# Attention exponentials 512 wide, per component, with a deeper lead of the score products

## What was changed

Each step is taken apart by component. There are now 2048 exponentials of 512 columns, each on a bank of its own of `pa` and `pb`; a score product waits for the exponential four products back, and it is issued three products ahead of the sums of its component. Sums wait for the exponential of their own component. The Fourier units are spread over the block away from the steps around the diagonal; VectorE's four parts are halved into eight, at the even steps 2 to 16. The sub-norm's root becomes one `pow` by -0.5 on GpSimd, once a block, between its copies of Q. Elsewhere only semaphore counts are doubled.

```diff
-                return sorted([0, opening] + [k for k in (7, 11, 15, 19, 23) if abs(k - opening) >= 3][:4])
+                free = [k for k in range(27) if not 4 * r - 2 <= k <= 4 * r + 1]
+                return [free[i * len(free) // 6] for i in range(6)]
...
-            def combine_places(r):
-
-                return {0: (4, 8, 12, 16), 1: (2, 8, 12, 16), 2: (2, 4, 6, 12)}.get(r, (2, 4, 6, 9))
+            def combine_places():
+
+                return range(2, 18, 2)
...
+                def rstd(m, copies=2 * len(blocks)):
+                    e.wait_ge(s_qp, copies)
+                    e.wait_ge(s_var, m + 1)
+                    e.tensor_tensor(out=ssb[:], in0=ssb[:], in1=mhalf[:], op=ALU.pow).then_inc(s_rstd, 1)
+
+                e.wait_ge(s_mhalf, 1)
                 for n, (h, r) in enumerate(blocks):
                     if n >= 2:
 
-                        e.wait_ge(s_qk, NT * (n - 1))
+                        e.wait_ge(s_qk, 2 * NT * (n - 1))
+                        if n >= 3:
+                            e.wait_ge(s_rstd, n - 2)
                         for c in range(2):
                             rows = slice(c * 64, c * 64 + 64)
                             e.tensor_copy(out=Qp[rows, n % 2, c, :], in_=QT[rows, h, r * 512:(r + 1) * 512]).then_inc(s_qp, 1)
+                        rstd(n - 2, 2 * (n + 1))
+                rstd(len(blocks) - 2)
+                rstd(len(blocks) - 1)
...
-                def qk(si):
+                def qk(u):
+
+                    si, c = divmod(u, 2)
                     n, h, r, kt = steps[si]
                     a = kt - 4 * r
 
                     wrong = {0: (0, 128, 0, 128), 1: (0, 256, 0, 0), 2: (256, 512, 1, 0), 3: (384, 512, 1, 0)}.get(a)
-                    ps = pa if si % 2 == 0 else pb
+                    ps = (pa if si % 2 == 0 else pb)[:, c * 512:(c + 1) * 512]
                     if kt == 0:
-                        e.wait_ge(s_qp, 2 * (n + 1))
-                    if si >= 2:
-                        e.wait_ge(s_exp, si - 1)
-                    for c in range(2):
-                        ins = e.matmul(ps[:, c * 512:(c + 1) * 512], lhsT=KT[:, h, kt * 128:(kt + 1) * 128], rhs=Qp[:, n % 2, c, :], start=True, stop=wrong is None)
+                        e.wait_ge(s_qp, 2 * n + c + 1)
+                    if u >= 4:
+                        e.wait_ge(s_exp, u - 3)
+                    ins = e.matmul(ps, lhsT=KT[:, h, kt * 128:(kt + 1) * 128], rhs=Qp[:, n % 2, c, :], start=True, stop=wrong is None)
                     if wrong is not None:
                         lo, hi, side, m0 = wrong
-                        for c in range(2):
-                            ins = e.matmul(ps[:, c * 512 + lo:c * 512 + hi], lhsT=ident16[:], rhs=Bt[:, h, side, m0:m0 + hi - lo], start=False, stop=True)
+                        ins = e.matmul(ps[:, lo:hi], lhsT=ident16[:], rhs=Bt[:, h, side, m0:m0 + hi - lo], start=False, stop=True)
                     ins.then_inc(s_qk, 1)
 
-                def av(si):
+                def av(u):
+                    si, c = divmod(u, 2)
                     n, h, r, kt = steps[si]
                     g = group_of(n, r, kt)
                     opens = kt == 0 or kt == 4 * r + 2
-                    e.wait_ge(s_exp, si + 1)
-                    for c in range(2):
-                        for j in range(4):
-                            idx = c * 4 + j
-                            if opens and idx % 3 == 0 and g >= 1:
-                                e.wait_ge(s_oev, 3 * (g - 1) + idx // 3 + 1)
-                            ins = e.matmul(acc_ap(idx), lhsT=Eb[:, si % 3, c, j * 128:(j + 1) * 128], rhs=VA[:, kt, h, :], start=(opens and idx % 3 == 0), stop=(closes(r, kt) and idx in (2, 5, 7)))
-                            if closes(r, kt) and idx in (2, 5):
-                                ins.then_inc(s_avb, 1)
+                    e.wait_ge(s_exp, u + 1)
+                    for j in range(4):
+                        idx = c * 4 + j
+                        if opens and idx % 3 == 0 and g >= 1:
+                            e.wait_ge(s_oev, 3 * (g - 1) + idx // 3 + 1)
+                        ins = e.matmul(acc_ap(idx), lhsT=Eb[:, si % 3, c, j * 128:(j + 1) * 128], rhs=VA[:, kt, h, :], start=(opens and idx % 3 == 0), stop=(closes(r, kt) and idx in (2, 5, 7)))
+                        if closes(r, kt) and idx in (2, 5):
+                            ins.then_inc(s_avb, 1)
                     ins.then_inc(s_av, 1)
...
-                qk(0)
-                qk(1)
+                for u in range(3):
+                    qk(u)
                 e.wait_ge(s_MB, 8)
                 for si, (n, h, r, kt) in enumerate(steps):
-                    if si + 2 < len(steps):
-                        qk(si + 2)
-                    if unit_at(n, r, kt):
-                        unit(*unit_at(n, r, kt))
-                    av(si)
+                    for c in range(2):
+                        u = 2 * si + c
+                        if u + 3 < 2 * len(steps):
+                            qk(u + 3)
+                        if c == 0 and unit_at(n, r, kt):
+                            unit(*unit_at(n, r, kt))
+                        av(u)
                     if kt == TURN and n >= 1:
                         turn(e, n - 1)
...
-                def rstd(m):
-                    e.wait_ge(s_var, m + 1)
-                    e.activation(out=ssb[:], in_=ssb[:], func=AF.Ln).then_inc(s_ln, 1)
-                    e.wait_ge(s_ln, m + 1)
-                    e.activation(out=ssb[:], in_=ssb[:], func=AF.Exp, scale=-0.5).then_inc(s_rstd, 1)
-
 
                 e.wait_ge(s_proj, 12 * NSP)
                 for c in range(4, 8):
@@ -657,35 +668,36 @@
                 for si, (n, h, r, kt) in enumerate(steps):
                     a = kt - 4 * r
                     ps = pa if si % 2 == 0 else pb
-                    e.wait_ge(s_qk, si + 1)
-                    if si >= 3:
-                        e.wait_ge(s_av, si - 2)
-                    e.activation(out=Eb[:, si % 3, :, :].rearrange("p c n -> p (c n)"), in_=ps[:, 0:1024], func=AF.Exp, bias=colb[:, h, a + 28:a + 29], scale=0.125).then_inc(s_exp, 1)
-                    if kt == 22 and n >= 1:
-                        rstd(n - 1)
-                rstd(len(blocks) - 1)
+                    for c in range(2):
+                        e.wait_ge(s_qk, 2 * si + c + 1)
+                        if si >= 3:
+                            e.wait_ge(s_av, 2 * si + c - 5)
+                        e.activation(out=Eb[:, si % 3, c, :], in_=ps[:, c * 512:(c + 1) * 512], func=AF.Exp, bias=colb[:, h, a + 28:a + 29], scale=0.125).then_inc(s_exp, 1)
...
-                if part == 0:
+                some = range(4 * (part % 2), 4 * (part % 2) + 4)
+                if part < 2:
                     e.wait_ge(s_oev, 6 * (m + 1))
-                    for idx in range(8):
+                    for idx in some:
                         e.tensor_scalar(out=oul(0, idx), in0=oul(0, idx), scalar1=fpm[:, h, 0, idx % 4:idx % 4 + 1], scalar2=None, op0=ALU.mult).then_inc(s_num, 1)
-                elif part == 1:
-                    for idx in range(8):
+                elif part < 4:
+                    for idx in some:
                         e.wait_ge(s_num, 16 * m + idx + 1)
                         e.scalar_tensor_tensor(out=oul(0, idx), in0=oul(1 + m % 2, idx), scalar=fpm[:, h, 1, idx % 4:idx % 4 + 1], in1=oul(0, idx), op0=ALU.mult, op1=ALU.add).then_inc(s_num, 1)
-                elif part == 2:
-                    e.wait_ge(s_num, 16 * (m + 1))
-                    e.reciprocal(out=rden[:], in_=Oul[:, 0, :, :].rearrange("p b v -> p (b v)")[:, 128:1032:129]).then_inc(s_nrm, 1)
-                    e.wait_ge(s_nrm, 9 * m + 1)
-                    for idx in range(8):
+                elif part < 6:
+                    if part == 4:
+                        e.wait_ge(s_num, 16 * (m + 1))
+                        e.reciprocal(out=rden[:], in_=Oul[:, 0, :, :].rearrange("p b v -> p (b v)")[:, 128:1032:129]).then_inc(s_nrm, 1)
+                        e.wait_ge(s_nrm, 9 * m + 1)
+                    for idx in some:
                         e.tensor_scalar(out=oul(0, idx)[:, 0:128], in0=oul(0, idx)[:, 0:128], scalar1=rden[:, idx:idx + 1], scalar2=None, op0=ALU.mult).then_inc(s_nrm, 1)
-                else:
+                elif part == 6:
                     e.wait_ge(s_nrm, 9 * (m + 1))
                     e.scalar_tensor_tensor(out=oul_rows(0), in0=oul_rows(4), scalar=lams[:, 4:5], in1=oul_rows(0), op0=ALU.mult, op1=ALU.add).then_inc(s_ot, 1)
+                else:
                     e.wait_ge(s_ot, m + 1)
                     for j in range(4):
```

More of the change, by code:

```diff
@@ L83, in build_program @@
         R2 = at("R2", [128, 4], I32, CON_O + 1984)
+        mhalf = at("mhalf", [128, 4], F32, CON_O + 2016)
         win_sb = mixT[:, 0:4, :].rearrange("p a (b n) -> p (a b) n", n=2048)
@@ L172, in build_program @@
```

(20 more changed lines are left out.)

## The program it belongs to

```python
def diff_attention(q, k, v, lam, slopes):          # q, k: (B, S, H, 2, 64)  v: (B, S, H, 128)
    ...
        s = jnp.einsum('bqhcd,bkhcd->bhcqk', qi, k,
                       preferred_element_type=jnp.float32) * scale
        s = s - slopes[None, :, None, None, None] * dist[None, None, None]
        p = jax.nn.softmax(s, axis=-1)
        a = p[:, :, 0] - lam * p[:, :, 1]
        return jnp.einsum('bhqk,bkhv->bqhv', a.astype(v.dtype), v)
...
        o_da = diff_attention(q, k, v, lam, slopes)
        o_da = rmsnorm(o_da, g_subln[l], SUBLN_EPS) * (1.0 - lambda_init)
        o_ft = fourier_mix(u, w_ft[l])
```

## Baseline

| what | us |
|---|---|
| measured times, median (lowest to highest of 3) | 2546.03 (2542.8 to 2798.42) |
| the profiled execution's own time, and the span of its slowest core | 2545.22, 2543.7 |
| spans of the 8 cores | 2536.0 to 2543.7 |
| busy: PE / ACT / DVE / POOL | 2427.1 / 1694.5 / 1309.3 / 306.6 |
| first exponential of the attention starts | 286.94 |
| last exponential starts, takes | 1414.38, 1.11 |
| Ln and Exp of the sub-norm's root, 32 of each, busy | 6.3, 6.6 |
| the 8 products of a Fourier unit of the first kind, in the chain that ended last | 0.63 |
| window 600 to 900: busy PE / ACT / DVE / POOL, of 300 us | 293.16 / 282.44 / 129.86 / 10.97 |

### Profiler output for the unedited kernel

How to read it: one execution, slowest core, us unless ns; L and a number is a source line. 1 busy time by engine, 2 the same in 40 slices (tenths; PEclk the granted TensorE clock), 3 DMA queues, 4 the chain that set the end, 5 groups by cost and what they waited for, 6 DMA issues and landing times.

```text
span 2543.7 us, 56675 instructions; the slowest of 8 cores (2536.0 to 2543.7 us)
## 1 busy us (share of the span) xinstructions
PE 2427.1 (95%) x20560; PEld 1623.2 (64%) x20560; DVE 1309.3 (51%) x2808; ACT 1694.5 (67%) x2137; POOL 306.6 (12%) x304
## 2 busy tenths in 40 slices
PE   5999799999999999999999899999999999999997
PEld 2445466666666666666666584857676675858484
DVE  2454444434443444434443584756666574848483
ACT  3443699999999999999999553545444453535352
POOL 1111000000000000000000130312212130303030
PEclk9999899999999999999999899999999999999999
DMA  9998900000000000022210441424233332424141
GB/s 169 142 145 85 116 10 14 12 12 14 12 12 14 14 12 12 12 53 51 85 43 2 148 145 66 158 83 142 100 132 110 112 122 104 146 82 146 64 150 42
DMA packets 126877, 196.63 MB, mean 77 GB/s; under 512 B 74704, under 2 KB 87632, under 8 KB 125264
## 3 DMA queue, kind: packets, MB, share of 16 engines
q1 hardware_dynamic: 75008, 163.63, 20.5%
q0 software_dynamic: 51600, 29.36, 9.8%
HBM read 191.39 MB, written 44.56 MB: 93 GB/s over the span
## 4 chain that ended last, share of the span: by engine, by line
PE 85%; ACT 8%; issue 3%; DVE 2%; DMA 1%; ACTq 0%; DVEq 0%; POOL 0%; POOLq 0%
PE pc L607 15%; PE pc L900 12%; PE pa L889 9%; PE pc L889 9%; PE pb L590 8%; PE pb L889 8%; PE pa L590 8%; ACT Eb L663 7%; PE pc L299 6%; PE pa L859 2%; PE pb L859 2%; PE pt L618 2%; PE pa L319 1%; PE pb L319 1%; DMA mixT<-w_in 1%
## 5 line engine op out<-in xcount | busy, mean ns | idle before, releaser
L607 PEld LDWEIGHTS pc<-VA,Eb 128*128 128x128 bf16 x8192 | 539.7, 98 | 219.0 <-issue 22.7
L607 PE MATMUL pc<-VA,Eb 128*128 128x129 bf16 x8192 | 646.4, 221 | 6.6 <-issue 2.8
L663 ACT ACTIVATE Eb<-pb,colb 128x1024 bf16<-128x1024 f32 x512 | 569.9, 1113 | 31.0 <-PE pb L590 24.3
L663 ACT ACTIVATE Eb<-pa,colb 128x1024 bf16<-128x1024 f32 x512 | 569.6, 1113 | 26.4 <-PE pa L590 18.1
L850 POOL TENSOR_TENSOR aT<-tgv 128x512 bf16<-128x512 f32 x176 | 223.9, 1274 | 829.5 <-ACT tgv L970 813.6
L590 PE MATMUL pa<-Qp,KT 128*128 128x512 bf16 x1024 | 304.5, 378 | 16.5 <-ACT Eb L663 7.9
L590 PE MATMUL pb<-Qp,KT 128*128 128x512 bf16 x1024 | 304.3, 378 | 16.3 <-ACT Eb L663 11.9
L900 PE MATMUL pc<-Wdn,aT 128*128 128x512 bf16 x1408 | 309.1, 379 | 6.6 <-DVE x L1054 5.5
L889 PE MATMUL pc<-mixT,wup 128*128 128x258 bf16 (+1 forms) x1920 | 242.1, 278 | 20.1 <-ACT mixT L955 10.0
L900 PEld LDWEIGHTS pc<-Wdn,aT 128*128 128x128 bf16 x1408 | 136.7, 98 | 168.5 <-issue 8.4
L889 PE MATMUL pa<-mixT,wup 128*128 128x258 bf16 (+1 forms) x1920 | 240.4, 277 | 0.0
(11 more groups left out here) (159 smaller groups left out, 2451.3 us busy)
## 6 DMA issues: line engine op xcount, KB each, us to landing
wup<-wup_s SPq DMA_DIRECT2D x176, 512.0 KB, 3.8
xt<-x SPq DMA_DIRECT2D x32, 512.0 KB, 8.2
x<-x SPq DMA_DIRECT2D x32, 512.0 KB, 3.6
y<-x SPq DMA_DIRECT2D x32, 512.0 KB, 2.6
wup_s<-w_up POOLq DMA_DIRECT2D x16, 704.0 KB, 16.5
y_s<-Yb SPq DMA_DIRECT2D x64, 128.0 KB, 1.7
Y<-y_s SPq DMA_DIRECT2D x16, 512.0 KB, 6.5
wdn_s<-w_down POOLq DMA_DIRECT2D x2, 2816.0 KB, 63.5
```

The costliest lines, as they stand in the source:

```text
L607: ins = e.matmul(acc_ap(idx), lhsT=Eb[:, si % 3, c, j * 128:(j + 1) * 128], rhs=VA[:, kt, h, :], start=(opens and idx % 3 == 0), stop=(clo ...
L663: e.activation(out=Eb[:, si % 3, :, :].rearrange("p c n -> p (c n)"), in_=ps[:, 0:1024], func=AF.Exp, bias=colb[:, h, a + 28:a + 29], scal ...
```

## Forecast, written ahead of the run

ScalarE was taken to bound attention: 2048 x 0.575 = 1178 us plus about 10 us of start and leftover waits is 1188 us against 1128.6, so 2546 + 59 = 2605 us, range 2560 to 2645.

## Measured

New time over old: 1.0235, so slower.

The changed kernel takes 2604.04 us (median of 4, 2601.41 to 2809.78) against 2546.11 us before: ratio 1.0235, 95% interval 1.0218 to 1.0253. A few executions of either kernel, the highest values among them, had the cores of a die at a lower granted clock; ratios leave them out. The profiled execution spans 2599.9 us on its slowest core, with a granted clock of 0.992.

A forecast was written before the change was run, and what follows sets the result against it.

The forecast's parts named there:

- ScalarE is the bound: Attention stage: ScalarE sets the pace, 1029 us of 1128.6 us, and stays the bound after the change; TensorE follows easily.
- a narrow exponential costs more than half: Attention exponentials: start-to-start time falls from 1.005 to about 0.575 us at 512 columns, not to 0.50.
- two biased sines of 128 and 1024 columns: Earlier profile rows, 393 ns and 1148 ns, from which the forecast took 0.84 ns a column for the exponentials.
- the waits and the root would leave the path: Attention stage: the change removes most of 100 us, waits for score products and 13 us of Ln and Exp.
- The sum: Attention stage after the change: 1188 us against 1128.6 us, 59 us more.
- The first term: Attention exponentials on ScalarE: 2048 x 0.575 = 1178 us.
- the second: Attention stage: about 10 us of start and leftover waits.
- The way to the other side: Attention: exponentials overlap, ScalarE under 1 us a step, TensorE bounds at 1.03 us, near 2475 us; faster by over 2%: 6%.

## Looking back

### Why the prediction was right

The main cause of the loss is the fixed part, 0.15 us, of each ScalarE instruction on the path. Attention is paced by ScalarE, and cutting 1024 exponentials of 1024 columns into 2048 of 512 raised its need from 1.005 to 1.16 us a step, 157 us over the stage, while the rest of the change took away some 96 us of waits and root: 61 us more, as measured. With the exponentials split alone and nothing else changed, the kernel took 2653.3 us against 2544.5: 108.8 us more. The deeper lead, and to a lesser part the root's move to GpSimd, took some 49 us of that back, down to 2604.0.

- That ScalarE is the bound was right. Splitting its instructions without touching TensorE's order cost 108.8 us. And in the changed kernel, with half of each exponential's columns left out and all of TensorE's work kept, the time fell from 2604.0 to 2445.2 us, TensorE's sums coming 0.44 us apart where they had come 0.58 us apart. Even in the changed kernel itself, groups of four sums that a Fourier unit had held back followed each other at 0.445 us. The profile's chain, the work that ended last followed back, says the contrary, 94% TensorE, as the records of its matmuls cover its waits: a product and its four sums were recorded with 0.38 and 0.39 us, 0.77 us in a pace of 0.58, and the same 8192 sums, of 220 ns each, count 646 us busy before and 805 after. The Trainium skill, "Perfetto Trace Analysis", section "Identifying the Most-Contended Engine", warns that the busy share of matmuls is no good measure of how near a kernel is to what TensorE can do, and names, beside the arithmetic achieved, the busy share of weight loads instead: the trace agrees, as with the same work spread over 2% more time the share of matmuls rose from 95% to 96%, and that of weight loads fell from 64% to 61%.
- That a narrow exponential costs more than half was right, and so was the way to its size: the forecast took the price of a column from two biased sines of 128 and 1024 columns, 0.84 ns, and the shortest exponentials of 512 and 1024 columns differ by 0.83 ns a column. That a sine of integers in SBUF would stand for an exponential read from PSUM was an assumption, and it held. The forecast was 0.575 us for 512 columns; it is 0.578. With four exponentials of 256 columns a step the kernel took 2929.2 us at 0.366 us each, the same line. The Trainium skill, "ScalarE: Activation LUTs", section "Rules for kernel authors", budgets about 0.3 us for each instruction with a bias column and about 0.83 ns an element. The slope agrees; of the fixed part, the shortest records hold 0.26 us, and back to back only 0.15 us is paid.
- That the waits and the root would leave the path was right. Of the 1128.6 us before, 1029 were exponentials, 13 the root, 57 visible idle time, and the 29 us that are left are put down to waits that the overlap of records hides; after, 1186 are exponentials and some 4 us all the rest. With the exponentials split and nothing else changed, some 40 us of waits were still there beside the root.
- The sum was 1178 us of exponentials and 10 us of start and waits, 1188; measured, 1186 and 4, 1189.7. The first term was 8 us too low and the second 6 us too high, and they nearly cancel. The 2 us that this leaves are more than made up for by 4.9 us less outside attention, of which the forecast had nothing and which is no more than the profiled cores differ by (2592.3 to 2599.9 us). That 2605 came within 1 us of 2604.0 is luck; the mechanism and the sizes of its terms aren't.
- The way to the other side, an exponential that overlaps its successor as a plain copy of 512 columns from PSUM did (0.48 us from start to start), didn't come about: the exponential takes 0.578 us, 0.10 us more than the copy. What a stage bound by TensorE would give was put at 2475 us; with half of the exponentials' columns left out it was 2445 us, 1.009 us a step in place of 1.03.
- The root on GpSimd, the units' new places and VectorE's smaller parts by themselves, with exponentials and products as before, took 2537.7 us, 6.8 us less than before: as far as that run shows, no part of the loss is theirs.

What stays open: the deeper lead wasn't run with exponentials of 1024 columns, for four banks hold only two such steps. So the 40 us that fell to 4 us are the worth of the lead under split exponentials, together with one semaphore for each component, and not of the lead alone. And why an exponential's fixed part is larger than a copy's isn't shown: no run changed its bias, its function or where it reads.

### What to carry to other kernels

Where an engine paces a stage, price a split by the distance between the ends of back-to-back instructions at two widths, not by busy time: here each further instruction cost 0.15 us at 256, 512 and 1024 columns alike, and there were 1024 more of them. Better decoupling can give back only the waits that exist (here some 100 us with the root), and a finer grain that costs 1024 x 0.15 us on the bound eats more than that. To learn which engine bounds a stage, take work from one of them and see whether the pace moves; a chain of waits with nearly all of the time on one engine can be wrong about it.

### What the runs showed of the hardware that wasn't expected

ScalarE's records drift. In unbroken runs of exponentials of 512 columns, starts are 0.570 us apart and ends 0.578, so the recorded duration grows by 8 ns with each, from 680 to as much as 1401 ns, and falls back when a product comes late: behind the Fourier unit shown above a product ended at 920.29, the next exponential started at 920.44, the record of two shrank from 1.60 to 1.39 us, and the ends kept their distance. Exponentials of 256 columns did the same (minimum 468, median 797 ns) while ScalarE was the bound, and stayed at 476 ns when TensorE was. At 1024 columns there was no such growth (1105 to 1119 ns). A mean duration well above the minimum was here a sign that the engine hardly ever waited: 930 against 680 ns with 3.1 us of idle time, 740 with 23.9 us.

GpSimd's `pow` over 128 x 4 elements took 1006 ns, where Ln and Exp on ScalarE took about 0.40 us together. Off the path it held VectorE up for 2.7 us in all; on it, the same root would cost more than it did before.
